# Expert selection two steps at a time, last table sums by tile, gathered pairs dealt anew, and a fourth place for the second tail's weights

**Trace summary.** The page is one execution under the profiler, slowest core; times in us unless marked ns, Lnnn a source line. Parts: engine busy times, 40 slices in busy tenths (PEclk is TensorE's granted clock), DMA queues, the critical chain, the costliest instruction groups (busy, mean ns, idle before and its releaser), DMA issues.

```text
span 1757.1 us, 18670 instructions
## 1 busy us (share of the span) xinstructions
PE 1667.0 (95%) x6844; PEld 1168.2 (66%) x6844; DVE 1195.2 (68%) x2485; ACT 241.5 (14%) x499; POOL 633.5 (36%) x536
## 2 busy tenths in 40 slices
PE   7999999989999779999998999999999999999996
PEld 6788878977555566888787666666666666344442
DVE  4443167121479779999887998886966777866666
ACT  1301034101112001211211221101101001000000
POOL 2000000000147713112664444656546645575340
PEclk9999999999999889999999999999999999999998
DMA  8615300874589967566998889999999999999995
GB/s 285 203 50 150 102 12 1 258 240 138 179 292 352 395 224 258 185 202 204 404 409 330 256 275 320 410 409 409 409 410 410 410 409 409 399 409 409 409 390 195
DMA packets 211623, 510.53 MB, mean 291 GB/s; under 512 B 14488, under 2 KB 109721, under 8 KB 210213
## 3 DMA queue, kind: packets, MB, share of 16 engines
q0 software_dynamic: 74672, 271.55, 40.5%
q1 hardware_dynamic: 136860, 237.79, 38.2%
HBM read 497.71 MB, written 16.29 MB: 293 GB/s over the span
## 4 chain that ended last, share of the span: by engine, by line
PE 68%; DVE 18%; DMA 9%; issue 3%; POOL 1%; ACT 1%; SPq 0%; DVEq 0%; ACTq 0%
PE ps L692 68%; DMA arena<-in_v_tab_dram 4%; DMA arena<-in_v_tab_dram,experts 2%; DVE arena L1477 2%; DVE arena L1503 2%; DVE arena L1462 2%; DVE i L1396 1%; DMA arena<-in_w_in_dram 1%; DMA arena<-in_w_mem_kv_dram 1%; DVE pos L1411 1%; DVE v L1395 1%; DVE best L1410 1%; PE ps L704 1%; DVE arena L1466 1%; DVE arena L1543 1%
## 5 line engine op out<-in xcount | busy, mean ns | idle before, releaser
L692 PE MATMUL ps<-arena 128*128 128x256 f32 (+7 forms) x5784 | 1476.8, 416 | 46.1 <-issue 9.2
L692 PEld LDWEIGHTS ps<-arena 128*128 128x128 f32 (+2 forms) x5784 | 1004.1, 188 | 506.0 <-issue 270.3
L654 POOL DMA_INDIRECT arena<-in_u_tab_dram,experts x256 | 328.6, 1284 | 740.2 <-DVE dots L1477 421.6
L1477 DVE CUSTOM_DVE_ANT_0 arena<-arena 128x1024 f32<-128x1024 f32 x256 | 311.8, 1222 | 86.0 <-DMA arena<-in_u_tab_dram,experts 85.6
L1503 DVE SCALAR_TENSOR_TENSOR arena<-arena,coef 128x1024 f32<-128x1024 f32 x232 | 298.9, 1288 | 101.4 <-DMA arena<-in_v_tab_dram,experts 100.5
L666 POOL DMA_INDIRECT arena<-in_v_tab_dram,experts x256 | 294.5, 1150 | 166.3 <-DVE arena L1503 98.9
L975 ACT ACTIVATE arena<-ps 128x256 f32<-128x256 f32 (+2 forms) x212 | 88.9, 426 | 658.7 <-PE ps L692 624.3
L975 ACT ACTIVATE arena<-ps,bT 128x128 f32<-128x128 f32 (+2 forms) x68 | 36.5, 537 | 297.8 <-PE ps L692 297.8
L1360 DVE TENSOR_TENSOR arena<-arena,ps 128x128 f32<-128x128 f32 (+1 forms) x32 | 13.3, 417 | 81.4 <-PE ps L692 69.5
L692 PE MATMUL ps<-hT_low,w_high 128*128 128x512 f32 x160 | 63.2, 395 | 0.6 <-DVE hT_low L1242 0.6
L692 PE MATMUL ps<-hT_high,w_high 128*128 128x512 f32 x160 | 62.8, 392 | 0.0
(11 more groups left out here) (134 smaller groups left out, 806.5 us busy)
## 6 DMA issues: line engine op xcount, KB each, us to landing
arena<-in_u_cols_dram SPq DMA_DIRECT2D x128, 512.0 KB, 6.8
arena<-in_v_tab_dram SPq DMA_DIRECT2D x128, 512.0 KB, 6.8
arena<-in_w_in_dram SPq DMA_DIRECT2D x37, 1024.0 KB, 5.5
arena<-in_w_o_dram SPq DMA_DIRECT2D x8, 1024.0 KB, 12.2
arena<-in_w_pq_dram SPq DMA_DIRECT2D x8, 1024.0 KB, 5.2
gates_kept<-arena SPq DMA_DIRECT2D x16, 512.0 KB, 5.2
arena<-gates_kept SPq DMA_DIRECT2D x8, 1024.0 KB, 11.2
beta_copies<-beta_rows SPq DMA_DIRECT2D x1, 4608.0 KB
```

The source lines that it names most:

```text
L654: nc.gpsimd.indirect_dma_start(out=u_ring[:, n % ROWS, :], out_offset=None, in_=u_tab[0], in_offset=bass.IndirectOffsetOnAxis(ap=experts[: ...
L692: return nc.tensor.matmul(dst, lhsT, rhs, start=start, stop=stop, skip_group_check=True)
L1477: nc.vector.tensor_tensor_reduce(row, row, h[:, GATHER[s // HEADS], :], 1.0, 0.0, ALU.mult, ALU.add, dots[:, s % 2, k:k + 1]).then_inc(u_u ...
```

**Timings so far.**

| what | value |
|---|---|
| time, median of 3 | 1760.88 us (1758.01 to 1762.47) |
| profiled execution: time, span | 1759.2 us, 1757.1 us |
| PE busy | 1667.0 us (95%), granted clock 0.983 |
| DVE busy | 1195.2 us (68%) |
| ACT, POOL busy | 241.5 us (14%), 633.5 us (36%) |
| HBM traffic | 497.71 MB read, 16.29 MB written, 293 GB/s over the span |
| chain that ended last | PE 68%, DVE 18%, DMA 9%, issue 3% |

**Computes.**

```python
def peer_sublayer(h, w_pq, sub_keys1, sub_keys2, u_tab, v_tab, ln_g, ln_b):
    ...
    s1 = jnp.einsum('thc,kc->thk', q[:, :, 0], sub_keys1.astype(jnp.float32))
    s2 = jnp.einsum('thc,kc->thk', q[:, :, 1], sub_keys2.astype(jnp.float32))
    v1, i1 = lax.top_k(s1, PEER_TOPK)          # 16 of 128
    v2, i2 = lax.top_k(s2, PEER_TOPK)
    cand = (v1[..., :, None] + v2[..., None, :]).reshape(n_tok, PEER_HEADS, PEER_TOPK * PEER_TOPK)
    sc, ic = lax.top_k(cand, PEER_TOPK)
    e1 = jnp.take_along_axis(i1, ic // PEER_TOPK, axis=-1)
    e2 = jnp.take_along_axis(i2, ic % PEER_TOPK, axis=-1)
    experts = (e1 * PEER_KEYS + e2).reshape(n_tok, PEER_HEADS * PEER_TOPK)
    gate = jax.nn.softmax(sc, axis=-1)
    ...
        act = jax.nn.gelu(jnp.einsum('tkd,td->tk', u_tab[ec], xc), approximate=False)
        return jnp.einsum('tk,tkd->td', gc * act, v_tab[ec])
    ...
    return layer_norm(ALPHA * h + y, ln_g, ln_b)
```

**Change tried.** The selection of the 16 experts is done for two steps together; of the 256 candidate sums only 112 are formed (the first four rows whole, of the other twelve the first four columns), and the chosen indices are found by one exclusive-or of 16-bit codes and a minimum, in the place of a comparison, a product and a sum. Norms take their statistics as the parts of a row come and use a shorter chain for the inverse root. The last three table blocks are summed tile by tile and half by half, each half being finished on its own, and the stored rows are read back eight blocks earlier. The pairs are dealt anew: 54 in place of 48 in the second tail, 36 in place of 8 beside the dense selections, 8 in place of 30 behind them, 12 in place of 22 in the scatter, and 65 in place of 67 in the last 64 blocks. The second tail's weights have four places, the fourth one where the scores of tiles 2 and 3 are put later.

```diff
-LATE_RING = 3
+LATE_SLOTS = (0, 1, 2, 4)
+LAST_SLOTS = (0, 1, 2)
...
-YO_PAIRS, TAIL_PAIRS = 44, 48
-TOP_PAIRS = 8
+YO_PAIRS, TAIL_PAIRS = 48, 54
+TOP_PAIRS = 36
 NORM_PAIRS = 6
-REST_PAIRS = 30
-TOP_LATE, TOP_SOON, LATEST = 46, 53, 116
-X_PAIRS = (22, 0)
+REST_PAIRS = 8
+SHARE_AFTER = 5
+STEP_PAIR = 2
+TOP_ROWS, TOP_COLS = 4, 4
+CANDS = TOP_ROWS * TOPK + (TOPK - TOP_ROWS) * TOP_COLS
+KEY_BITS, ROW_BITS = 7, 11
+X_PAIRS = (12, 0)
...
+LAST = 3
+OUT_CHUNKS = D // CHUNK
...
-TOP_PAIR = {TOPK * (s - 2) + TOP_AT: s for s in range(2, GN)}
-TOP_PAIR = {TOP_LATE if s == 4 else TOP_SOON if s == 5 else TOPK * 5 if s == 7 else LATEST if s == 8 else p: s for p, s in TOP_PAIR.items()}
+TOP_PAIR = {6: 2, 55: 4, 74: 6, 117: 8, 134: 10, 166: 12, 198: 14}
 YO_UNITS = 24
-HELD, EXP_AT = 48, 40
+HELD, EXP_AT = 48, 57
+TOP_FROM, TOP_END = 4, 54
+BACK_AT = KEYS - 8
...
-        return max(0, YO_PAIRS * (n - FIRST_TOPS) // (YO_UNITS - 1 - FIRST_TOPS))
+        return max(0, min(YO_PAIRS, YO_PAIRS * (n - FIRST_TOPS) // (YO_UNITS - 2 - FIRST_TOPS)))
...
-    out, held, loads = [], {}, {}
+    out, held, loads = [], {LATE_SLOTS[-1]: ("O", PAIRS - 1)}, {}
     for i, (key, last) in enumerate(c):
-        slot = i % RING if i < late else (i - late) % LATE_RING
+        if i < late:
+            slot = i % RING
+        elif key[0] == "pq" and key[2] == 1:
+            slot = LAST_SLOTS[key[1] % len(LAST_SLOTS)]
+        else:
+            slot = LATE_SLOTS[(i - late) % len(LATE_SLOTS)]
...
+        slot4 = at(88, 8).rearrange("p (k n) -> p k n", k=DK)
...
+                if e == BACK_AT:
+                    sp.wait_ge(u_used, GN * TOPK)
+                    sp.wait_ge(h_out, 16)
+                    sp.dma_start(h_back, h_kept.rearrange("p (r d) -> p r d", r=GT)).then_inc(h_in, 16)
...
+            def last_sums():
+
+                for e in range(KEYS - LAST, KEYS):
+                    pe.wait_ge(vt_landed[e % TAB_RING], 16 * (e // TAB_RING + 1))
+                for r in range(GT):
+                    for half in range(2):
+                        for e in range(KEYS - LAST, KEYS):
+                            last = table_sum(e, r, half)
+                        last.then_inc(y_full, 1)
...
-            for e in range(KEYS):
+            for e in range(KEYS - LAST):
                 table_sums(e)
                 if e == 0:
                     pe.wait_ge(drained, 1)
                 if CW + AHEAD + e < KEYS:
                     table_dots(CW + AHEAD + e)
+            last_sums()
...
-            top_pairs = lambda e: TAIL_PAIRS + NORM_PAIRS + min(TOP_PAIRS, e * TOP_PAIRS // 36)
-            rest_pairs = lambda e: top_pairs(CW) + REST_PAIRS * max(0, e - 34) // (CW - 34)
+            top_pairs = lambda e: TAIL_PAIRS + NORM_PAIRS + min(TOP_PAIRS, max(0, e - TOP_FROM) * TOP_PAIRS // (TOP_END - TOP_FROM))
+            rest_pairs = lambda e: top_pairs(CW) + REST_PAIRS * max(0, e - TOP_END) // (CW - TOP_END)
...
+            def column_stats(x, i, j, parts):
+
+                width = D // parts
+                c.add(nc.vector.bn_stats(stats[:, i, j, :], x[:, j * width:(j + 1) * width]))
...
-                for _ in range(3):
-                    c.link(nc.vector.tensor_tensor(rs[:, 3, at_n], rs[:, 2, at_n], rs[:, 2, at_n], ALU.mult))
-                    c.link(nc.vector.tensor_tensor(rs[:, 3, at_n], rs[:, 3, at_n], rs[:, 0, at_n], ALU.mult))
-                    c.link(nc.vector.tensor_scalar(rs[:, 4, at_n], rs[:, 3, at_n], -0.5, 1.5, ALU.mult, ALU.add))
-                    c.link(nc.vector.tensor_tensor(rs[:, 2, at_n], rs[:, 2, at_n], rs[:, 4, at_n], ALU.mult))
+                for old, new in ((2, 4), (4, 2), (2, 4)):
+                    c.link(*[nc.vector.scalar_tensor_tensor(
+                        out=rs[:, 3, r:r + 1], in0=rs[:, old, r:r + 1], scalar=rs[:, 5, r:r + 1],
+                        in1=rs[:, old, r:r + 1], op0=ALU.mult, op1=ALU.mult) for r in tiles])
+                    c.link(nc.vector.scalar_tensor_tensor(out=rs[:, new, at_n], in0=rs[:, 3, at_n], scalar=1.5,
+                                                          in1=rs[:, old, at_n], op0=ALU.add, op1=ALU.mult))
...
+                    column_stats(h_tile(tile), r, n, OUT_CHUNKS)
...
+            def top_halves(first):
+
+                steps = range(first, first + STEP_PAIR)
+                for s in steps:
+                    if s < GN:
+                        wait_done(dve, ("SC", s // HEADS, s % HEADS, s // HEADS))
+                    else:
+                        wait_done(dve, ("SC", 1, s % HEADS, 0))
+                halves = [(i, x, score_of(s)[:, x * KEYS:(x + 1) * KEYS]) for i, s in enumerate(steps) for x in range(2)]
+                replaced = []
                 for r in range(2):
-                    lo, hi = 8 * r, 8 * r + 8
-                    src = score_of(s) if r == 0 else s12b
-                    c.link(*[nc.vector.max(v12[:, x, lo:hi], half(src, x)) for x in range(2)])
-                    c.add(*[nc.vector.max_index(i12[:, x, lo:hi], v12[:, x, lo:hi], half(src, x)) for x in range(2)])
-                    if r == 0:
-                        c.add(*[nc.vector.match_replace(half(s12b, x), v12[:, x, lo:hi], half(src, x), LOWEST)
-                                for x in range(2)])
+                    top = slice(8 * r, 8 * r + 8)
+                    known = []
+                    for n, (i, x, src) in enumerate(halves):
+                        if r == 1:
+                            dve.wait_ge(dve_step, replaced[n])
+                        c.add(nc.vector.max(v12[:, i, x, top], src))
+                        known.append(c.value())
+                    for (i, x, src), value in zip(halves, known):
+                        dve.wait_ge(dve_step, value)
+                        c.add(nc.vector.max_index(i12[:, i, x, top], v12[:, i, x, top], src))
+                    for i, x, src in halves if r == 0 else ():
+                        c.add(nc.vector.match_replace(src, v12[:, i, x, top], src, LOWEST))
+                        replaced.append(c.value())
...
+            def top_pairs(first):
+
+                steps = slice(first, first + STEP_PAIR)
+                c.wait()
+                wide = cand[:, :, 0:TOP_ROWS * TOPK].rearrange("p s (a b) -> p s a b", a=TOP_ROWS)
+                narrow = cand[:, :, TOP_ROWS * TOPK:CANDS].rearrange("p s (a b) -> p s a b", b=TOP_COLS)
+                c.add(nc.vector.tensor_tensor(
+                    wide, v12[:, :, 0, 0:TOP_ROWS].unsqueeze(3).broadcast_to([P, STEP_PAIR, TOP_ROWS, TOPK]),
+                    v12[:, :, 1, :].unsqueeze(2).broadcast_to([P, STEP_PAIR, TOP_ROWS, TOPK]), ALU.add))
+                c.add(nc.vector.tensor_tensor(
+                    narrow, v12[:, :, 0, TOP_ROWS:TOPK].unsqueeze(3).broadcast_to([P, STEP_PAIR, TOPK - TOP_ROWS, TOP_COLS]),
+                    v12[:, :, 1, 0:TOP_COLS].unsqueeze(2).broadcast_to([P, STEP_PAIR, TOPK - TOP_ROWS, TOP_COLS]), ALU.add))
+                summed = c.value()
...
+                c.add(nc.vector.tensor_tensor(codes, i12[:], iota_z[:].unsqueeze(1).broadcast_to([P, STEP_PAIR, 2, TOPK]),
+                                              ALU.add))
+                dve.wait_ge(dve_step, summed)
...
+                c.link(nc.vector.scalar_tensor_tensor(out=wanted, in0=skip, scalar=0.0, in1=place, op0=ALU.max,
+                                                      op1=ALU.add))
+                for i in range(STEP_PAIR):
+                    c.add(nc.vector.tensor_tensor(
+                        pick[:, i], codes[:, i].unsqueeze(2).broadcast_to([P, 2, TOPK, TOPK]),
+                        wanted[:, i].unsqueeze(1).unsqueeze(3).broadcast_to([P, 2, TOPK, TOPK]), ALU.bitwise_xor))
+                c.wait()
+                rows = lambda t: t.rearrange("p s x k -> p (s x k)")
+                into = found if first < GN else keys_raw[:, first - GN:first - GN + STEP_PAIR]
+                c.add(nc.vector.tensor_reduce(rows(into), pick.rearrange("p s x k a -> p (s x k) a"), AX.X, ALU.min))
+                if first < GN:
                     c.wait()
-                if s < GN:
-                    nc.vector.tensor_scalar(neg_max[:, s:s + 1], best[:, s, 0:1], -1.0, None, ALU.mult
-                                            ).then_inc(best_ready, 1)
-                c.link(nc.vector.tensor_scalar(ab[:, 0, :], pos[:], 4, None, ALU.logical_shift_right),
-                       nc.vector.tensor_scalar(ab[:, 1, :], pos[:], TOPK - 1, None, ALU.bitwise_and))
-                c.link(nc.vector.tensor_tensor(
-                    pick.rearrange("p x k a -> p (x k) a"),
-                    ab[:].rearrange("p x k -> p (x k)").unsqueeze(2).broadcast_to([P, 2 * TOPK, TOPK]),
-                    iota_f[:].unsqueeze(1).broadcast_to([P, 2 * TOPK, TOPK]), ALU.is_equal))
-                c.link(nc.vector.tensor_tensor(
-                    pick, pick, i12[:].unsqueeze(2).broadcast_to([P, 2, TOPK, TOPK]), ALU.mult))
-                if s >= GN:
```

(136 more changed lines are left out.)

62 lines of the change are left out of this document (24 added, 38 removed).

**Forecast.** TensorE was taken to set the end, waiting in four places on which the change acts. The terms, 8 + 12 + 4 - 4 + 4 + 4 = 28 us saved, gave 1733 us, between 1715 and 1751 us.

**Outcome.** The edit hardly moved the run time (+0.47%).

The changed kernel takes 1768.66 us (median of 20 runs, 1761.79 to 1773.82) against 1760.39 us for the kernel before (20 runs): a ratio of 1.0047, with a 95% interval of 1.0037 to 1.0057. It is slower by some 8 us, where 28 us less was forecast. The profiled execution took 1765.0 us, somewhat less than the median; its span is 1763.2 us, 6.1 us over that of before, so the traces account for 6 of the 8 us.

What follows compares the result with a forecast made beforehand.

Steps and rivals of the forecast that it cites:

- The tail: six more pairs cost up to 17 us of DMA time: Second tail: six more pairs bring 6.3 MB, up to 17 us; earlier weights from the fourth place leave 4 us net loss.
- the 13 us credited to the fourth place: Second tail: earlier weights through the fourth place were to cut the pairs' cost from up to 17 us to 4 us.
- Slower if the moved gathers starve the tail's weights: Second tail: full 17 us of starved weights, later gathers and held-up dots end near 1768 us; slower given 0.06.
- The selection's shorter work gives "8 us back" beside the dots: Dense steps: selection saves about 1.6 us of VectorE a step; with pairs spread evenly, 8 us come back beside the dots.
- Ten dots fewer save "12 us" in the scatter: Scatter, VectorE 92.6 of 100 us busy: ten pairs fewer remove ten dots of 1.22 us, saving 12 us.
- Early statistics and a shorter chain save "4 us" at the tail's norm: Second tail's first norm, where TensorE waits 10.5 us for VectorE: early statistics and shorter chain save 4 us.
- Sums by half tiles save "4 us" net at the end (7 less 3): End: of 12.7 us VectorE work after the last matmul about 6 remain, saving 7; awaiting the last block returns 3.
- Two pairs fewer among the sums save "4 us": Last stage: two pairs fewer, 2.1 MB at about 409 GB/s, save some 4 us.
- its terms had added up to 32: All forecast savings, 8 + 12 + 4 + 4 + 4 us, without the 4 us net loss in the second tail.

**Why the time rose, and where the prediction went wrong.**

The main cause of the slower time is that pairs were dealt to the second tail ahead of its last branch product. The second tail is the last part of the mixing sublayer for tiles 1 to 3; a pair is two gathered rows for each of 128 tokens, 1.05 MB, with a dot and a weighted sum on VectorE. VectorE works in program order, and TensorE's product with `w_o` needs VectorE's sum for the last branch. The change puts 48 pairs ahead of that sum where 41 stood. While the gathers keep the DMA full, a pair takes about 3.4 us (dots in the changed kernel's trace start at 574.90, 578.25 and 581.66). TensorE had finished the branch products by 585.5 us and stood for 30.8 us, until 0.1 us after VectorE's sum; `w_o` had landed at 587.8. With the old deal of the tail put back alone, and all else of the change kept, the kernel took 1744.9 us instead of 1768.66: 1.0% less than before the change, where the whole change took 0.5% more. By these ratios the new deal costs 1.5%, some 26 us. The same deal made alone in the kernel before took 1774.85 us against 1762.52.

- **The tail: six more pairs cost up to 17 us of DMA time, the fourth place for weights brings most of it back, "the net loss" is 4 us: wrong, and the step that failed.** The forecast put the cost on the wrong wait: gathers that delay the weights. The weights were there in time; the wait was for VectorE, whose program order puts the pairs ahead of the work TensorE needs. The full 17 us was near the truth, since the product with `w_o` began 16.7 us later: the bytes of the gathers do count, as they set the pace of VectorE's pairs (its own work is some 2.5 us of a pair's 3.4, and it waits for rows in the rest). What was not there is the 13 us credited to the fourth place. A further place for weights shortens waits for weights, and the kernel before had just one here, 3.1 us for `w_in`, beside 6.8 us for VectorE. That one did go, but TensorE only ran ahead into a longer wait. With three places in the changed kernel the time stayed the same within the noise (ratio to before 1.0043 against 1.0047).
- **Slower if the moved gathers starve the tail's weights, the joint first selection starts them late and the dots are held up, "1768 us": the time was near by luck, the mechanism was another.** The weights were not starved into the critical path, and the joint selection was not needed: in the kernel before, the deal alone, without it, delays the product by 14.0 us.
- **The selection's shorter work gives "8 us back" beside the dots: mis-sized.** From the first transposes behind the norm to those of the shares it took 284.4 us before and 282.0 after, 2.4 us less. TensorE's idle time of 5.9 us between 880 and 940 shrank to 1.4, but it was 4.3 us instead of 3.2 between 700 and 880, where more gathers run now (340 GB/s against 248). VectorE's saving was there (a step's operations add up to 6.3 us in place of 8.3 by VectorE's groups, some 32 us over the 16 dense steps), but VectorE then stood 39.1 us waiting for the exponentials, whose place the change had fixed at block 57. Time taken from an engine that is not awaited is worth nothing until work is put into it.
- **Ten dots fewer save "12 us" in the scatter: right in kind, a little large.** From the transposes of the shares to the first table sum it is 129.1 us in place of 138.4, so 9.3 us.
- **Early statistics and a shorter chain save "4 us" at the tail's norm: near in size, but eaten by the deal.** TensorE's wait fell by 1.2 us, from 10.5 to 9.3. The new deal leaves one pair behind the last output unit and ahead of the norm (a dot and a weighted sum, together 2.5 us, from 660.75 us on). With the old deal put back the wait was 7.0 us, 3.5 less than before; with the new deal made alone in the kernel before, with its old norm, it was 17.2.
- **Sums by half tiles save "4 us" net at the end (7 less 3): wrong in sign.** What follows the last matmul fell from 16.5 to 11.9 us, not to the 9.5 that a saving of 7 meant, since VectorE's work on the first tile (1743.71 to 1752.83) outlasts the sums of the second. The wait for the last block was foreseen at 3 us and is 4.4. The earlier read of the stored rows was not priced: 1 MB goes ahead of table block 120 in the same queue, and TensorE waits 2.6 us there. With the whole end put back the time fell by 0.39% by the ratios to before, near 7 us (5.4 us by the medians); with the rows alone read late again by about 4 us (0.24%).
- **Two pairs fewer among the sums save "4 us": partly seen.** 2.1 MB at 409 GB/s is 5.1 us. With the end as before, the sums took 661.3 us against 663.8, so 2.5 us.

Without the new deal the rest of the change gained 1.0%, some 18 us, where its terms had added up to 32.

What was not tried is the old deal together with the old end; whether the two gains add is open. Open too is why the product with `w_o` began anywhere from 616.30 to 621.57 us in the five traces that keep the new deal; that is 18.9 to 24.2 us later than with the old deal put back, and seven pairs at 3.4 us are 23.8.

**What to carry to other kernels.**

Before work is moved into a stage, look for what stands behind it in its engine's program order: an engine that is 75% busy can still be the one awaited, if the moved work lies ahead of the result that the bounding engine needs. A wait that the profile calls "issue" is resolved by the timeline of all engines around its end. And a load that is brought forward takes its place in the queue of the loads the bounding engine lives on; give it a moment when that queue is ahead.

**What the runs showed of the hardware.**

While both had work, the DMA served gathers and plain loads by equal numbers of packets, not by equal bytes. The DMA view of the changed kernel from 587 to 605 us, when both had work all the time (packets, MB, share of the 16 engines' time):

```profile
DMA packets 3050, 7.10 MB, mean 394 GB/s; under 512 B 188, under 2 KB 1695, under 8 KB 3049
...
q0 software_dynamic: 1525, 5.55, 78.8%
q1 hardware_dynamic: 1524, 1.54, 24.8%
...
arena<-in_u_tab_dram,experts POOLq DMA_INDIRECT x6, 9.4
```

The gathers (q0) and the weight loads (q1) moved 1525 and 1524 packets; from 570 to 587 us it was 1445 and 1442. A gather packet carries 3.6 KB on average (5.55 MB over 1525), one of the weight loads, whose rows are 256 numbers of 4 bytes, 1.0 KB; so the gathers took 78% of the bytes. A pair of 1.05 MB at 5.55 MB in 18 us would take 3.4 us, which is the pace at which VectorE worked them. GpSimd, which issues the gathers, also spends its whole time on them here, two in 3.4 us; but a gather takes 9.4 us from its issue to its landing (last line), so that some five are on their way at once, which speaks against GpSimd as the limit. The Trainium skill, page "DMA: Bandwidth & Descriptors", section "Queues, rings and completion order", says that each engine goes round the queues that have work, draining a whole packet of one before it turns to the next. The equal counts here, 1525 and 1524, agree with such turns. The section's packet is typically 9 to 17 descriptors, while the weight loads' packets in this profile are single rows of 1.0 KB, so how many of them make up a turn this trace does not show.

Between 600 and 620 us, where TensorE stood until 616.3, the granted clock was 0.50, the lower of its two levels, and it was still 0.50 from 616 to 620, when the product with `w_o` had begun. In the kernel before it was also 0.50 from 599 to 603, at the beginning of the same product behind a wait of 6.8 us. The product took 43.6 us against 43.9 before, so the longer wait cost no more clock than the shorter one.
